# The first two chunks of an input projection, done third by third while the token rows are prepared

### What is the reference?

```python
def rmsnorm(x, g):
    y = x * rsqrt(mean(x * x, axis=-1, keepdims=True) + EPS)
    return y * g

p = rmsnorm(h, pre) @ wi                     # (1104, 1024) @ (1024, 3222)
(gq, gk, gv, glr, gg, pv, pg, fq, fk, fv, ff, fg) = split(p, SPLIT_IDX, axis=-1)
g = log_sigmoid(glr @ w_up + b_gate) / 16    # gate of the linear attention
logf = log_sigmoid(ff + bf)                  # forget gate of the softmax attention
# behind it: gated linear attention, a pooling mixer and forgetting softmax attention on p,
# then h + rmsnorm(concat(...) @ wo, post)
```

### Which lines change?

- Row transposes of a tile are made and released in two halves of four, always to banks 6 and 7, where before whole tiles went to banks 4, 5 and 6, 7 in turn. `x_pre` on VectorE takes each half by itself.
- The roots and their refinement are computed for two tiles at a time (tile 0 alone); a square root of one value stands ahead of the first tile on ScalarE.
- The first two chunks are computed together: third 0 of chunks 0 and 1, then third 1 of both, then third 2 of both. The last three tiles are transposed within the first third. The six gate jobs stand in the last third of chunk 1, one after each of its last six groups of three products.
- The weights of chunk 1 are loaded behind the sixth tile of rows and split earlier.

```diff
-STEPS = {0: (2, 14), 4: (2, 24), 5: (17, 24), 6: (14, 24), 8: (12, 24), 13: (8, 20), 14: (12, 24), 16: (6, 24)}
+STEPS = {4: (2, 24), 5: (17, 24), 6: (14, 24), 8: (12, 24), 13: (8, 20), 14: (12, 24), 16: (6, 24)}
...
                 if i == 3:
                     load_w(0)
+                if i == 5:
+                    load_w(1)
...
-            load_w(1)
...
             for i in range(9):
                 if i not in DVE_LOW:
                     x_low(g, i).then_inc(xlo_done, 1)
-                if i == 2:
-                    w_low(0)
-
-            g.wait_ge(xt_full, 9)
+                if i in (2, 3):
+                    w_low(i - 2)
+
+            g.wait_ge(xt_full, 2 * 9)
...
-            w_low(1)
...
-            def x_squares(t):
+            def x_squares(i):
+                t = XORDER[i]
                 act.wait_ge(d_x[t], 16 if t < NTILE else 32)
                 m = n_of(t)
+                if i:
+                    act.wait_ge(sq_done, i)
                 act.activation(squares[0:m, :], xrows[0:m, t, :], ACT.Square,
                                accum_out=ssq[0:m, t:t + 1]).then_inc(sq_done, 1)
-                act.wait_ge(sq_done, XORDER.index(t) + 1)
-                act.activation(refine[0:m, t:t + 1], ssq[0:m, t:t + 1], ACT.Identity, bias=eps[0:m, :], scale=1.0 / D)
-                act.activation(rstd[0:m, t:t + 1], ssq[0:m, t:t + 1], ACT.Sqrt, bias=eps[0:m, :], scale=1.0 / D
+
+            def x_roots(i, n_):
+                t = XORDER[i]
+                m = n_of(t)
+                act.wait_ge(sq_done, i + n_)
+                act.activation(refine[0:m, t:t + n_], ssq[0:m, t:t + n_], ACT.Identity, bias=eps[0:m, :], scale=1.0 / D)
+                act.activation(rstd[0:m, t:t + n_], ssq[0:m, t:t + n_], ACT.Sqrt, bias=eps[0:m, :], scale=1.0 / D
                                ).then_inc(rms_done, 1)
...
-            for i, t in enumerate(XORDER):
-                x_squares(t)
-                if i >= 2:
+            link(act.activation(zstat[:, 0:1], eps[:, :], ACT.Sqrt))
+            x_squares(0)
+            x_roots(0, 1)
+            for i in range(1, 9, 2):
+                x_squares(i)
+                if i >= 3:
+                    x_high(i - 3)
+                x_squares(i + 1)
+                x_roots(i, 2)
+                if i >= 3:
                     x_high(i - 2)
-                if i == 4:
-                    w_high(0)
-            x_high(7)
-            x_high(8)
-            w_high(1)
+                if i in (3, 5):
+                    w_high((i - 3) // 2)
+            for i in range(6, 9):
+                x_high(i)
...
-                dve.wait_ge(rms_done, i + 1)
-                r, f = (x[0:m, t:t + 1] for x in (rstd, refine))
-                rsqrt(r, f)
-                dve.tensor_scalar(xrows[0:m, t, :], xrows[0:m, t, :], r, f, ALU.mult, ALU.mult
-                                  ).then_inc(xs_done, 1)
+                if i == 0:
+                    dve.wait_ge(rms_done, 1)
+                    rsqrt(rstd[0:m, t:t + 1], refine[0:m, t:t + 1])
+                elif i % 2:
+                    dve.wait_ge(rms_done, (i + 3) // 2)
+                    r, f = rstd[:, t:t + 2], refine[:, t:t + 2]
+                    link(dve.reciprocal(r, r))
+                    link(dve.tensor_tensor(f, f, r, ALU.mult))
+                    link(dve.tensor_tensor(f, f, r, ALU.mult))
+                    link(dve.tensor_scalar(f, f, -0.5, 1.5, ALU.mult, ALU.add))
+                dve.tensor_scalar(xrows[0:m, t, :], xrows[0:m, t, :], rstd[0:m, t:t + 1], refine[0:m, t:t + 1],
+                                  ALU.mult, ALU.mult).then_inc(xs_done, 1)
...
-                src = PS[:, u:u + 2, :].rearrange("p b (k t) -> p (b k) t", t=P)[:, :, 0:m]
-                dve.tensor_tensor(xg[:, i % 3, :, 0:m], src, gpre[:, :, None].to_broadcast([P, KT, m]), ALU.mult
-                                  ).then_inc(xg_done, 1)
+                for half in range(2):
+                    dve.wait_ge(xt_full, 2 * i + half + 1)
+                    ks = slice(4 * half, 4 * half + 4)
+                    dve.tensor_tensor(xg[:, i % 3, ks, 0:m], PS[:, 6 + half, :].rearrange("p (k t) -> p k t", t=P)[:, :, 0:m],
+                                      gpre[:, ks, None].to_broadcast([P, 4, m]), ALU.mult).then_inc(xg_done, 1)
...
             def x_transposes(i):
                 t = XORDER[i]
-                u = 4 + 2 * (i % 2)
                 m = n_of(t)
                 pe.wait_ge(xs_done, i + 1)
-                if i >= 2:
-                    pe.wait_ge(xg_done, i - 1)
-                for k in range(KT):
-                    ins = pe.transpose(PS[:, u + k // 4, P * (k % 4):P * (k % 4) + m],
-                                       xrows[0:m, t, P * k:P * k + P], ident[0:m, 0:m])
-                ins.then_inc(xt_full, 1)
+                for half in range(2):
+                    if i:
+                        pe.wait_ge(xg_done, 2 * (i - 1) + half + 1)
+                    for n_ in range(4):
+                        k = 4 * half + n_
+                        ins = pe.transpose(PS[:, 6 + half, P * n_:P * n_ + m], xrows[0:m, t, P * k:P * k + P],
+                                           ident[0:m, 0:m])
+                    ins.then_inc(xt_full, 1)
+
+            def first_chunks():
+
+                rows_at = {(0, 0, 1): 6, (0, 1, 1): 7, (0, 1, 5): 8}
+                for t in range(3):
+                    for c in range(2):
+                        if t == 0:
+                            pe.wait_ge(wlo_done, c + 1)
+                            pe.wait_ge(whi_done, c + 1)
+                        if c == 0:
+                            x_low_done(pe, (3, 6, 8)[t])
+                        cols = slice(TH * t, TH * t + TH)
+                        m = chunk_width(c)
+                        out = PS[0:m, 3 * c + t, 0:TH]
+                        jobs = SIDE[0] if (t, c) == (2, 1) else []
+                        for k in range(KT):
+                            high, low = wh[:, c, k, 0:m], wl[:, c, k, 0:m]
+                            pe.matmul(out, high, xh[:, k, cols], start=(k == 0), stop=False)
+                            pe.matmul(out, high, xl[:, k, cols], start=False, stop=False)
+                            ins = pe.matmul(out, low, xh[:, k, cols], start=False, stop=(k == KT - 1))
+                            if (t, k) == (2, KT - 1):
+                                ins.then_inc(in_full, 1)
+                            if (t, c, k) in rows_at:
+                                x_transposes(rows_at[t, c, k])
+                            if k >= 2:
+                                for key in jobs[k - 2:k - 1]:
+                                    side(key)
...
             for i in range(6):
                 x_transposes(i)
-            for c in range(NCHUNK):
+            first_chunks()
+            for c in range(2, NCHUNK):
                 project_in(c)
```

More of the change, by code:

```diff
@@ L594, in outputs @@
                     sp.wait_ge(xs_done, 9)
-                    sp.wait_ge(xt_full, 9)
+                    sp.wait_ge(xt_full, 2 * 9)
                     sp.dma_start(hist_rows, a["state_pool"][0].rearrange("b t c -> (b t) c")).then_inc(d_hist, 16)
@@ L876, in x_high @@
                 t = XORDER[i]
-                act.wait_ge(xg_done, i + 1)
+                act.wait_ge(xg_done, 2 * (i + 1))
                 for r0, r1, col in xcols(t):
@@ L1152, in x_scale @@
                 m = n_of(t)
-                dve.wait_ge(rms_done, i + 1)
-                r, f = (x[0:m, t:t + 1] for x in (rstd, refine))
-                rsqrt(r, f)
-                dve.tensor_scalar(xrows[0:m, t, :], xrows[0:m, t, :], r, f, ALU.mult, ALU.mult
-                                  ).then_inc(xs_done, 1)
+                if i == 0:
[10 more added lines that the diff above has]
+                                  ALU.mult, ALU.mult).then_inc(xs_done, 1)
             def x_pre(i):
                 m = n_of(XORDER[i])
-                u = 4 + 2 * (i % 2)
-                dve.wait_ge(xt_full, i + 1)
                 if i >= 3:
                     x_low_done(dve, i - 3)
-                src = PS[:, u:u + 2, :].rearrange("p b (k t) -> p (b k) t", t=P)[:, :, 0:m]
-                dve.tensor_tensor(xg[:, i % 3, :, 0:m], src, gpre[:, :, None].to_broadcast([P, KT, m]), ALU.mult
-                                  ).then_inc(xg_done, 1)
+                for half in range(2):
[3 more added lines that the diff above has]
+                                      gpre[:, ks, None].to_broadcast([P, 4, m]), ALU.mult).then_inc(xg_done, 1)
             dve.wait_ge(d_gpre, 16)
@@ L1597, in project_in @@
                 pe.wait_ge(whi_done, c + 1)
[L1598 to L1602, removed]
+                chunk_stored(pe, c - 2)
+                jobs = SIDE[c - 1]
                 first, last = STEPS.get(c - 1, (3, 3 * KT))
@@ L1605, in project_in @@
                 for t in range(3):
-                    if c == 0:
```

(3 more changed lines are left out.)

### What did one profiled run look like?

How to read it: one execution, slowest core, us unless ns; L and a number is a source line. 1 busy time by engine, 2 the same in 40 slices (tenths; PEclk the granted TensorE clock), 3 DMA queues, 4 the chain that set the end, 5 groups by cost and what they waited for, 6 DMA issues and landing times.

```text
span 765.7 us, 12863 instructions
## 1 busy us (share of the span) xinstructions
PE 707.9 (92%) x4976; PEld 549.5 (72%) x4976; DVE 391.1 (51%) x683; ACT 244.8 (32%) x397; POOL 160.4 (21%) x136
## 2 busy tenths in 40 slices
PE   3699999999999999999999966999999988999995
PEld 3569999998888889999999633544555342488884
DVE  4912923742333303069999732455364757174343
ACT  6647342211111246121211222243533355222211
POOL 3482311211110011212111100102110155122120
PEclk9999999999999999999999977999999998999999
DMA  8121131031000032422111557555655160012332
GB/s 256 41 60 45 28 67 30 21 91 28 13 20 26 4 76 86 115 89 56 28 28 38 166 151 206 166 148 162 197 163 156 32 259 4 1 55 97 111 110 82
DMA packets 65718, 67.26 MB, mean 88 GB/s; under 512 B 15044, under 2 KB 58939, under 8 KB 65657
## 3 DMA queue, kind: packets, MB, share of 16 engines
q1 hardware_dynamic: 64841, 64.04, 28.5%
q0 software_dynamic: 816, 2.39, 1.1%
HBM read 57.70 MB, written 8.68 MB: 87 GB/s over the span
## 4 chain that ended last, share of the span: by engine, by line
PE 77%; DVE 8%; ACT 5%; SPq 4%; issue 3%; DMA 2%; POOL 0%; ACTq 0%; DVEq 0%
PE PS L1613 13%; PE PS L1614 12%; PE PS L1615 12%; PE PS L1578 4%; PE PS L1577 4%; PE PS L1579 4%; PE PS L1878 4%; PE PS L1901 3%; PE PS L1861 3%; PE PS L1792 2%; PE PS L1840 2%; DMA kpage<-in_cache_fox_k_dram 2%; SPq L677 2%; PE PS L1710 1%; SPq L703 1%
## 5 line engine op out<-in xcount | busy, mean ns | idle before, releaser
L1613 PE MATMUL PS<-xh,wh 128*128 128x368 f32 (+1 forms) x624 | 219.0, 351 | 2.5 <-DVE xl L534 1.3
L1614 PE MATMUL PS<-xl,wh 128*128 128x368 f32 (+1 forms) x624 | 206.8, 331 | 0.0
L1615 PE MATMUL PS<-xh,wl 128*128 128x368 f32 (+1 forms) x624 | 206.3, 331 | 0.0
L768 POOL TENSOR_TENSOR wl<-wr,wh 128x1024 fp32r<-128x1024 f32 (+1 forms) x26 | 65.3, 2512 | 288.3 <-ACT wh L889 288.3
L1613 PEld LDWEIGHTS PS<-xh,wh 128*128 128x128 f32 (+1 forms) x624 | 115.7, 185 | 12.9 <-issue 6.6
L1614 PEld LDWEIGHTS PS<-xl,wh 128*128 128x128 f32 (+1 forms) x624 | 115.9, 186 | 2.9
L1615 PEld LDWEIGHTS PS<-xh,wl 128*128 128x128 f32 (+1 forms) x624 | 115.9, 186 | 1.5
L1456 DVE CUSTOM_DVE_ANT_0 junk<-PS,RA 128x272 bf16<-128x272 f32 (+9 forms) x84 | 39.3, 507 | 59.9 <-PE PS L1865 41.2
L1577 PE MATMUL PS<-woh,yh 128*128 128x512 f32 (+1 forms) x144 | 56.8, 395 | 1.8 <-POOL yl L852 1.8
L1579 PE MATMUL PS<-woh,yl 128*128 128x512 f32 (+1 forms) x144 | 56.6, 393 | 0.0
L1319 DVE RECIPROCAL RA<-RA 128x1104 f32<-128x1104 f32 x8 | 56.4, 7053 | 0.3
(11 more groups left out here) (291 smaller groups left out, 997.1 us busy)
## 6 DMA issues: line engine op xcount, KB each, us to landing
wr<-in_w_in_dram SPq DMA_DIRECT2D x24, 512.0 KB, 3.8
kpage<-in_cache_fox_k_dram SPq DMA_DIRECT2D x64, 192.0 KB, 2.7
pagesB<-in_cache_fox_v_dram SPq DMA_DIRECT2D x32, 192.0 KB
RA<-in_cache_fox_v_dram SPq DMA_DIRECT2D x32, 192.0 KB
YF<-in_x_prompt_dram SPq DMA_DIRECT2D x8, 512.0 KB, 6.1
xres<-in_x_prompt_dram SPq DMA_DIRECT2D x8, 512.0 KB, 4.1
out_y_p_dram<-zout SPq DMA_DIRECT2D x16, 256.0 KB, 2.0
wo_raw_a<-in_w_out_dram SPq DMA_DIRECT2D x6, 512.0 KB, 5.7
```

Source lines behind the costliest of these rows:

```text
L768: g.tensor_tensor(wl[:, c % 2, :, 0:m], wr[:, c % 2, :, 0:m], wh[:, c % 2, :, 0:m].bitcast(F32), ALU.subtract).then_inc(wlo_done, 1)
L1613: pe.matmul(out, high, xh[:, k, cols], start=(k == 0), stop=False)
L1614: pe.matmul(out, high, xl[:, k, cols], start=False, stop=False)
L1615: ins = pe.matmul(out, low, xh[:, k, cols], start=False, stop=(k == KT - 1))
```

### How fast was the old version?

| what | before |
|---|---|
| time, median of 3 runs | 766.62 us (763.67 to 772.61) |
| the profiled execution: its time, its span | 767.4 us, 765.7 us |
| PE busy (matmul) | 707.9 us, 92% of the span |
| DVE busy | 391.1 us, 51% |
| ACT busy | 244.8 us, 32% |
| POOL busy | 160.4 us, 21% |
| the three lines of projection products (L1613 to L1615), 624 each | 632.1 us busy, 2.5 us idle before them |
| row transposes (L1590), 72 | 15.2 us busy, 17.1 us idle before them |
| share of PE in the chain that ended last | 77% |

### What was predicted before the run?

TensorE, busy for 92% of the span, was taken to bound the kernel. It gains 6 us by the end of chunk 1, but the wait at chunk 4 grows to about 6 us, leaving some 1 us: 765.6 us, range 761.5 to 769.5.

### Faster or slower?

The kernel now needs 0.96% more time.

| what | before | after |
|---|---|---|
| time, median of 16 runs | 766.84 us (763.04 to 772.61) | 774.86 us (770.48 to 778.86) |
| ratio to before, 95% interval | | 1.0096 (1.0063 to 1.0128) |
| the profiled execution: its time, its span | 767.4 us, 765.7 us | 775.62 us, 773.9 us |
| mean granted clock of TensorE | 0.971 | 0.955 |
| PE busy (matmul) | 707.9 us | 711.4 us |

The two medians stand at 1.0105; the ratio in the table is the one that goes with the interval. The times of the kernel before fall into two groups, nine of 763.0 to 767.1 us and seven of 771.0 to 772.6 us, so that its median moves with how many of each there are; its profiled execution is of the first group.

The account below looks back on a forecast made before the run.

Parts of the forecast that it names:

- First product 3 us earlier, at 24.5 us, by a shorter loop on VectorE: Start of the projection: VectorE's loop of rows gets some 0.3 us shorter per tile, first product about 3 us earlier.
- From the first product to the last gate 34.9 us: TensorE's stretch through chunks 0 and 1: from 24.5 us, the last gate and chunk 1 both end near 59.4 us.
- the sum: TensorE from first product: 24 us products, 3.3 transposes, about 1.7 slow start, about 1 wait, 4.9 gates.
- Chunk 4 waits for a copy that comes 30 us behind the last gate: Start of chunk 4: needs VectorE's copy of chunk 2, behind logarithms and scans; this 30 us chain moves only with the last gate.
- The wait itself: TensorE's wait at chunk 4 for the copy of chunk 2: grows from 0.8 us to about 6 us.
- About 1 us is left, by a chain that starts 0.7 us earlier: Whole kernel: TensorE gains 6 us, most given back at chunk 4; last gate moves from 60.13 to 59.4 us.
- The other side: Rival at the rows: first product does not move, last gate 2 us later, kernel 768.8 us; no chance of its own given.

### Why was the prediction wrong, and what cost the 8 us?

The main cause: chunk 0's result is the start of the longest chain in this part of the kernel (six gate jobs, logarithms and exponentials on ScalarE, scans on VectorE, and behind them, in VectorE's order, the copy of chunk 2 that TensorE needs for chunk 4), and the change ends chunk 0 7.0 us later, at 53.9 us instead of 46.9 us. Of these, 2.65 us are the later first product (30.02 us instead of 27.37 us), and 4.35 us the longer way from there (23.9 us instead of 19.55 us), as two thirds of chunk 1, 4.0 us each, now go ahead of chunk 0's end and only in part fill waits. On top of that the packed gate jobs halve TensorE's clock for 13.7 us, and the wait that follows halves it again. From the two traces, at the first side job of chunk 4 (97.53 us before, 108.51 us after):

| term | us |
|---|---|
| chunk 0 ends later (46.92 to 53.91 us) | +7.0 |
| from there to the end of the last gate: 13.1 us before, 14.5 us after | +1.3 |
| from the last gate to the end of the copy of chunk 2: 30.1 us before, 30.4 us after | +0.3 |
| half clock behind the wait of 3.8 us: 9.8 us from that copy to the side job instead of 7.4 us | +2.4 |
| sum | +11.0 |

Of these 11.0 us the profiled execution has 8.2 us left at its end, and the medians 8.0 us. The whole 10.9 us are still there when the last projection product starts (427.49 and 438.43 us); the part behind it takes 338.2 us before and 335.5 us after. In six other kernels with that same part it took 336.2 to 338.4 us, so that these 2.7 us are not shown to come from the change.

With chunk 0 finished ahead of the last two thirds of chunk 1, the gate jobs as packed as before and moved along with it, the changed kernel took 1.0048 of the time before (1.0018 to 1.0078) in place of 1.0096 (1.0063 to 1.0128). With the old order and the old gate jobs, but the new row preparation, it took 1.0012 (0.9964 to 1.0059). The first shows that the order makes half of the loss; the second, that the late rows alone cost little in the old order, where waits behind the first product take up part of them. In the new order there are none to take them up: the 2.65 us at the first product go whole into the end of chunk 0 by the traces, but no run had the new order with the old rows, so this share is read and not tried. With chunk 0 first and the gate jobs spaced, the clock held at the gates and the kernel took 1.0062 (1.0032 to 1.0093), no less than with packed ones: there TensorE stood 5.0 us before chunk 4 instead. So what the packing costs in the changed kernel is not the sum of its own terms in the table, and was not tried by itself.

The steps of the prediction:

- **First product 3 us earlier, at 24.5 us, by a shorter loop on VectorE: wrong.** It came at 30.0 us, 2.65 us later than before. The start did come earlier (VectorE's first operation at 7.20 us in place of 9.59 us), and was lost again. Fewer small operations did not make VectorE faster, as what holds it are stalls beside GpSimd: a multiplication of 128 x 2 values takes 0.17 us at 15.70 us and 2.28 us at 22.58 us, ending at 24.86 us with GpSimd's `xl` operation (22.49 to 24.84 us), and the scaling behind it takes 2.79 us instead of 0.81 us, while GpSimd splits the weights of chunk 1 (24.80 to 27.13 us). With the new row preparation alone, moving that split behind the rows brought the scaling back to 0.81 us and the first product from 30.03 to 28.43 us; the other 1.1 us were not traced to one part. The Trainium skill ("SBUF — State Buffer", section "Who interferes with whom") says that VectorE's `tensor_scalar` can take a port pair that it shares with GpSimd, and that the second to issue then blocks fully. The trace agrees: both start within 0.1 us behind GpSimd's operation (22.58 and 22.49 us, 24.90 and 24.80 us), and the first ends within 0.02 us of it, the second 0.6 us behind the end of the split.
- **From the first product to the last gate 34.9 us: too short by 3.5 us.** To the end of chunk 0 it took 23.9 us (25.0 us in the sum); from there to the last gate 14.5 us, against the 9.9 us that the sum had with 4 us of products. At full clock six gates 1.51 us apart would have ended at 64.7 us instead of 68.4 us (an estimate from the first gate at 56.34 us, five steps and 0.81 us): 3.7 us of it is the clock. With the 5.5 us of the first product this makes the 9.0 us by which the last gate missed the forecast (59.4 us, 68.4 us measured).
- **The clock was not in the sum, and it should have been.** In the kernel before, changed only so that a gate job stands after each three products instead of six, the granted clock fell from 1.00 to 0.52 for 10.3 us and the kernel took 769.64 us against 765.13 us. The same packing one group later, with the wait ahead of the first gate back at 0.24 us, let the clock fall the same (0.52 for 13.8 us); the kernel with chunk 0 first and the gate jobs one after each six products held 1.00. The Trainium skill ("TensorE: Matmul & The Clock Gate", section "Part 1: The HAM clock gate") has the clock set by how busy the engine has been of late. The profile's busy time does not tell the two cases apart: from 47.0 to 52.2 us TensorE is shown busy for 4.96 of 5.20 us both in the kernel before, where the clock held, and in the one packed a group later, where it fell at the end of that stretch. The runs decide: the packing of the gate jobs, of 16 rows each, is what differs.
- **Chunk 4 waits for a copy that comes 30 us behind the last gate: right.** From the end of the last gate to the end of that copy it was 30.1 us before, 30.4 us after, 30.4 us with the rows alone, 30.3 us with chunk 0 first and spaced gates, 30.1 us with chunk 0 first and packed gates. In the kernel before with packed gates, and with the same packing one group later, it was 31.8 and 31.0 us, as ScalarE's part of the chain then also waits for the end of chunk 1, which the half clock delays. This is why TensorE's head start on chunk 1 buys nothing. The wait itself was put at 6 us and was 3.8 us; TensorE had lost 6.9 us of work to the half clock on the way (13.7 us of it).
- **About 1 us is left, by a chain that starts 0.7 us earlier: wrong, and by its own rule.** The chain moves with the last gate, and that moved by 8.3 us the other way. The sum itself had chunk 0 ending near 49.5 us, 2.6 us later than before, and counted on an early first product to hold that loss and on the packed gate jobs to make good for it. Neither came. The other side was named (rows delayed by the split of chunk 1's weights and the half tiles, first product unmoved, last gate 2 us later, 768.8 us), and sized too small by the clock and by the late rows: the last gate came 8.3 us later.

### What carries over to other kernels?

Before filling an engine's waits with work from further down, look at what the delayed result feeds: work pulled ahead of the head of a dependent chain is paid as far as it does more than fill waits (here 8.0 us of products moved that head by 4.35 us), and what it gains waits at the chain's end. Put the product that feeds the longest chain first, and the filler behind it, also where thirds of both are ready at the same time. Spread small products like these gate jobs between full ones, but do not count on time from it by itself; read the granted clock in the stretch of a change, and count what a new wait does to it as well as the wait.

### What was unexpected of the hardware?

- TensorE's clock fell to half with hardly any idle time ahead of it in the profile (0.24 us in the 5.2 us before one of the falls): with a gate job of 16 rows (0.88 us) after each three products it fell in every one of the four traces with that packing, with one after each six in none of the four traces without it (the kernel before; with the new rows alone; the same with chunk 1's weights split late; chunk 0 first with spaced jobs). At half clock products start 0.31 us apart in place of 0.17, and a gate job takes 1.48 us in place of 0.88.
- Waits of 3.8 and 5.0 us at chunk 4 were each followed by half clock, for 5 and 4 us; waits of 0.8 and 1.1 us in the same place were not.
- The record of the granted clock cannot be trusted in the first 30 us: it shows 1.00 in the kernel before and 0.50 after the change from 20 us on, but eight row transposes take 1.97 and 1.94 us in both, against 1.09 and 1.03 us later. Durations are the surer sign.
